# Attention outputs of layer two computed feature-major for head pairs, with the first weight tile loaded and split earlier

**Profiler page.** How to read it: one execution, slowest core, us unless ns; L and a number is a source line. 1 busy time by engine, 2 the same in 40 slices (tenths; PEclk the granted TensorE clock), 3 DMA queues, 4 the chain that set the end, 5 groups by cost and what they waited for, 6 DMA issues and landing times.

```text
span 2169.5 us, 25483 instructions
## 1 busy us (share of the span) xinstructions
PE 2090.3 (96%) x9839; PEld 1715.9 (79%) x9839; DVE 795.9 (37%) x1241; ACT 492.6 (23%) x944; POOL 1502.6 (69%) x801
## 2 busy tenths in 40 slices
PE   7999999999999989999999999999998989999997
PEld 5888888888877677888888887787887767888886
DVE  4342222211436444222221032864356335555301
ACT  5122111111335332211111034133101133222101
POOL 7787777788866321777778777544587866777775
PEclk9999999999999998999999999999999989999998
DMA  4232333333222100333333322111232222222332
GB/s 159 85 97 92 97 97 97 102 99 101 88 83 69 49 21 30 102 97 97 97 103 98 97 91 88 65 62 45 65 96 87 93 78 80 96 96 96 101 94 78
DMA packets 67556, 187.87 MB, mean 87 GB/s; under 512 B 6905, under 2 KB 20497, under 8 KB 67473
## 3 DMA queue, kind: packets, MB, share of 16 engines
q1 hardware_dynamic: 66272, 184.08, 26.8%
q10 hardware_dynamic: 1200, 2.63, 0.4%
HBM read 184.59 MB, written 2.10 MB: 86 GB/s over the span
## 4 chain that ended last, share of the span: by engine, by line
PE 92%; DVE 4%; ACT 2%; POOL 1%; DMA 1%; issue 1%; SPq 0%; POOLq 0%; DVEq 0%; ACTq 0%
PE stream_bank L838 28%; PE stream_bank L839 28%; PE stream_bank L840 28%; PE stream_bank L1109 1%; PE work_bank L1134 1%; PE work_bank L1452 1%; PE work_bank L832 1%; DVE s_arena L2567 0%; PE work_bank L1411 0%; POOL s_ring_low L736 0%; PE work_bank L1346 0%; PE work_bank L820 0%; DMA s_ring<-in_w_even 0%; POOL s_ring_high L734 0%; DVE s_arena L2594 0%
## 5 line engine op out<-in xcount | busy, mean ns | idle before, releaser
L734 POOL TENSOR_TENSOR s_ring_high<-s_ring,s_zero 128x1024 fp32r<-128x1024 f32 (+2 forms) x362 | 656.6, 1814 | 612.0 <-DMA s_ring<-in_w_up 164.7
L736 POOL TENSOR_TENSOR s_ring_low<-s_ring,s_ring_high 128x1024 fp32r<-128x1024 f32 (+2 forms) x362 | 829.7, 2292 | 28.4
L838 PE MATMUL stream_bank<-s_hn,s_ring_high 128*128 128x512 f32 x1704 | 671.8, 394 | 9.7 <-DVE s_hn L2028 7.0
L840 PE MATMUL stream_bank<-s_hn,s_ring_low 128*128 128x512 f32 x1704 | 666.3, 391 | 0.0
L839 PE MATMUL stream_bank<-s_hn,s_ring_high 128*128 128x512 f32 x1704 | 666.2, 391 | 0.0
L838 PEld LDWEIGHTS stream_bank<-s_hn,s_ring_high 128*128 128x128 f32 x1704 | 321.4, 189 | 82.0 <-issue 8.7
L840 PEld LDWEIGHTS stream_bank<-s_hn,s_ring_low 128*128 128x128 f32 x1704 | 321.1, 188 | 68.6
L839 PEld LDWEIGHTS stream_bank<-s_hn,s_ring_high 128*128 128x128 f32 x1704 | 321.5, 189 | 66.3
L838 PE MATMUL stream_bank<-s_act,s_ring_high 128*128 128x512 f32 x528 | 205.4, 389 | 0.0
L839 PE MATMUL stream_bank<-s_act,s_ring_high 128*128 128x512 f32 x528 | 205.4, 389 | 0.0
L840 PE MATMUL stream_bank<-s_act,s_ring_low 128*128 128x512 f32 x528 | 205.4, 389 | 0.0
(11 more groups left out here) (400 smaller groups left out, 2315.1 us busy)
## 6 DMA issues: line engine op xcount, KB each, us to landing
s_ring<-in_w_up SPq DMA_DIRECT2D x132, 512.0 KB, 3.5
s_ring<-in_w_down SPq DMA_DIRECT2D x24, 512.0 KB, 3.5
s_ring<-in_w_merge SPq DMA_DIRECT2D x24, 512.0 KB, 3.5
s_ring<-in_w_down SPq DMA_DIRECT2D x24, 448.0 KB, 3.3
s_ring<-in_w_ple SPq DMA_DIRECT2D x20, 512.0 KB, 3.5
s_ring<-in_w_even SPq DMA_DIRECT2D x16, 512.0 KB, 3.5
s_ring<-in_w_odd SPq DMA_DIRECT2D x13, 512.0 KB, 3.5
s_ring<-in_w_gla SPq DMA_DIRECT2D x13, 512.0 KB, 3.3
```

The source lines that it names most:

```text
L734: nc.gpsimd.tensor_tensor(hi, ring[:, s, 0:n], zero[:].to_broadcast([P, n]), ALU.add).then_inc(w_high, 1)
L736: nc.gpsimd.tensor_tensor(ring_low[:, s, 0:n], ring[:, s, 0:n], hi.bitcast(F32), ALU.subtract).then_inc(split_ready[s], 1)
L838: nc.tensor.matmul(o, w(0), x(0), start=start, stop=False)
L840: return nc.tensor.matmul(o, w(1), x(0), start=False, stop=stop)
```

**Starting point.**

| what | value |
|---|---|
| median of the timed runs | 2177.55 us |
| the profiled execution's own time, its span | 2171.21 us, 2169.5 us |
| TensorE busy | 2090.3 us (96% of the span) |
| VectorE, ScalarE, GpSimd busy | 795.9, 492.6, 1502.6 us |
| chain that ended last | TensorE 92%, VectorE 4%, ScalarE 2% |
| mean granted TensorE clock | 0.982 |
| attention output products (L1134), 160 instructions | 748.7 to 846.1 us |
| turning of the attention outputs (L1204), 64 instructions | 835.7 to 850.4 us |
| TensorE waiting for the first split weights (L736) | 15.2 us |

**Computes.**

```python
def causal_block_attention(q, k, v):            # 8 heads, 96 features in q and k, 64 in v, 512 tokens
    ...
        s = jnp.where(k_idx[None, :] <= q_idx[:, None], s, -jnp.inf)
        pr = jax.nn.softmax(s, axis=-1).astype(v.dtype)
        return jnp.einsum('bhqk,bkhv->bqhv', pr, v)

def odd_mixer(hn, positions, ...):
    z = hn @ w_in
    ...
    y_c = latent_attention(q_lat, kv_lat, k_pe, ...)                     # 512 features: 8 heads x 64
    h_m = mlstm_chunkwise(...)                                           # recurrent, 4 heads x 128
    y_d = jax.nn.sigmoid(mo) * rmsnorm(h_m, g_mh).reshape(bsz, seq, MLSTM_HEADS * MLSTM_V)
    return jnp.concatenate([y_c, y_d], axis=-1) @ w_out
```

**Patch.**

1. The attention outputs are made for two heads at once (`pair_out`, at n = 2, 4, 6 and within `odd_out`). The stationary operand is now v (128 keys x 64 features), the moving one the turned probabilities, 512, 384, 256 and 128 query columns wide for the four key blocks. The even head writes partitions 0 to 63, the odd head 64 to 127, and their instructions alternate. `head_out` and `turn_out` are gone.
2. The reciprocals of the softmax sums (`pair_shares`) are spread over 64 partitions and turned to rows by eight products with the identity for each pair; ScalarE copies them to SBUF and VectorE multiplies the pair's output with them.
3. The turned probabilities are kept by key block, the odd head's in space of `k_t`; ScalarE copies the first part and VectorE the other two. TensorE now waits for all three parts of a head's probabilities before it turns the first.
4. The recurrent heads are turned after the last head's probabilities, gate projection halves are spread over six heads, and `odd_out` takes its inputs in the order 0, 1, 2, 4, 5, 6, 7, 3, with the last pair after the third.
5. The first four weight tiles are loaded in turn with the parts of x, and the first tile is split in two halves, the first product waiting for the first half only.

```diff
+KEY_PARTS = (((0, 0), (0, 1), (0, 2), (0, 3)), ((1, 1), (1, 2), (1, 3), (3, 3)), ((2, 2), (2, 3)))
+PAIR_AT = {2: 0, 4: 1, 6: 2}
...
-    if n == 6:
-        return [("hy", h) for h in range(MLSTM_HEADS)]
-    if n == 7:
-        return [("y", j) for j in range(3)]
     return []
 
 
-MO_HALVES = {0: [(1, 0)], 1: [(1, 1)], 2: [(2, 0), (2, 1)], 3: [(3, 0)], 4: [(3, 1)]}
+MO_HALVES = {0: [(1, 0)], 1: [(1, 1)], 2: [(2, 0)], 3: [(2, 1)], 4: [(3, 0)], 5: [(3, 1)]}
...
-        if n:
-            order.append(("out", n - 1))
+        if n in PAIR_AT:
+            order += [("row", PAIR_AT[n]), ("pair", PAIR_AT[n])]
         order += beside_head(n) + [("turned", 3 * n + part) for part in range(3)]
-    return order + [("out", MLA_HEADS - 1), ("y", 3)]
+    return order + [("hy", h) for h in range(MLSTM_HEADS)] + [("row", 3), ("pair", 3)]
...
+        pair_rows = (inter, mq)
+
+        def pair_row(j):
+
+            return pair_rows[j // 2][:, j % 2, :]
+
+        def prob_keys(head, key):
+
+            if head % 2:
+                return (k_t[:, 0:2, 0:256], k_t[:, 0:3, 256:384], k_t[:, 2:4, 0:128], k_t[:, 3, 256:384])[key]
+            lo, n = ((0, 4), (4, 3), (8, 2), (7, 1))[key]
+            return probT[:, lo * P:(lo + n) * P]
+
+        def prob_part(head, part):
+
+            if head % 2:
+                return (k_t[:, 0:2, 0:256], k_t[:, 0:4, 256:384], k_t[:, 2:4, 0:128])[part]
+            return (probT[:, 0:4 * P], probT[:, 4 * P:8 * P], probT[:, 8 * P:10 * P])[part]
+
+        def shaped(v, like):
+
+            return v if len(like.shape) == 2 else v.rearrange("p (a b) -> p a b", a=like.shape[1])
...
+                for to, src in pieces(q):
+                    sp.dma_start(to, src).then_inc(slot_loaded[q], 16)
             for name, units, _, _ in STAGES:
                 u0, g, _ = base[name]
-                u = u0
+                u = max(u0, SLOTS)
...
-            for u in range(SLOTS):
+            pool.wait_ge(slot_loaded[0], loaded[0])
+            for half in range(2):
+                cut = slice(512 * half, 512 * half + 512)
+                hi = ring_high[:, 0, cut]
+                nc.gpsimd.tensor_tensor(hi, ring[:, 0, cut], zero[:].to_broadcast([P, 512]), ALU.add).then_inc(*((w_high, 1) if half else (first_high, 1)))
+                pool.wait_ge(*((w_high, 1) if half else (first_high, 1)))
+                nc.gpsimd.tensor_tensor(ring_low[:, 0, cut], ring[:, 0, cut], hi.bitcast(F32), ALU.subtract).then_inc(
+                    *((split_ready[0], 1) if half else (first_half, 1)))
+            for u in range(1, SLOTS):
                 split(u, D)
...
+                    if u + i == 0 and k == 0:
+                        pe.wait_ge(first_half, 1)
+                    else:
+                        wait_unit(pe, u + i)
...
             def head_turned(head):
 
-                for part, (lo, tiles) in enumerate(PROB_PARTS):
+                for part in range(3):
+                    stream.wait_done(pe, AG["scores", 3 * head + part])
+                for part, blocks in enumerate(KEY_PARTS):
                     m = AW["turned", 3 * head + part]
                     work.wait_free(pe, m)
-                    stream.wait_done(pe, AG["scores", 3 * head + part])
-                    for j in range(sum(tiles) + len(tiles)):
-                        mm = nc.tensor.transpose(work.bank(m)[:, j * P:(j + 1) * P], prob[:, head % 2, lo + j * P:lo + (j + 1) * P], ident[:])
+                    for o, (key, i) in enumerate(blocks):
+                        at = PROB_AT[i] + key * P
+                        mm = nc.tensor.transpose(work.bank(m)[:, o * P:(o + 1) * P], prob[:, head % 2, at:at + P], ident[:])
                     mm.then_inc(work.full[m % BANKS], 1)
 
-            def head_out(head):
-
-                m = AW["out", head]
+            def pair_out(j):
+
+                m = AW["row", j]
                 work.wait_free(pe, m)
-                for part in range(3):
-                    work.wait_done(pe, AW["turned", 3 * head + part])
+                pe.wait_ge(rden_ready, j + 1)
                 for i in range(NT):
-                    for j in range(i + 1):
-                        at = PROB_AT[i] + j * P
-                        mm = nc.tensor.matmul(work.bank(m)[:, i * 64:i * 64 + 64], probT[:, at:at + P],
-                                              v_m[:, j, head * 64:head * 64 + 64], start=(j == 0), stop=(j == i))
+                    for e in range(2):
+                        c = NT * (2 * j + e) + i
+                        mm = nc.tensor.matmul(work.bank(m)[64 * e:64 * e + 64, i * P:(i + 1) * P], rden[:, c:c + 1].to_broadcast([P, 64]),
+                                              ident[:], start=True, stop=True)
+                mm.then_inc(work.full[m % BANKS], 1)
+                m = AW["pair", j]
+                work.wait_free(pe, m)
+                for head in (2 * j, 2 * j + 1):
+                    for part in range(3):
+                        work.wait_done(pe, AW["turned", 3 * head + part])
+                for key in range(NT):
+                    for e in range(2):
+                        head = 2 * j + e
+                        x = prob_keys(head, key)
+                        mm = nc.tensor.matmul(shaped(work.bank(m)[64 * e:64 * e + 64, key * P:T], x), v_m[:, key, head * 64:head * 64 + 64], x,
+                                              start=(key == 0), stop=(key == NT - 1))
                 mm.then_inc(work.full[m % BANKS], 1)
...
-            def turn_out(j):
-
-                m = AW["y", j]
-                work.wait_free(pe, m)
-                for e in range(2):
-                    head = 2 * j + e
-                    work.wait_done(pe, AW["out", head])
-                    for t in range(NT):
-                        mm = nc.tensor.matmul(work.bank(m)[64 * e:64 * e + 64, t * P:(t + 1) * P], k_t[:, t, head * 96:head * 96 + 64], ident[:],
-                                              start=True, stop=True)
-                mm.then_inc(work.full[m % BANKS], 1)
...
-                    if n:
-                        head_out(n - 1)
+                    if n in PAIR_AT:
+                        pair_out(PAIR_AT[n])
...
-                    if n == 6:
-                        pe.wait_ge(hv_ready, NT)
-                        for h in range(MLSTM_HEADS):
-                            turn_chunk("hy", h, hv)
-                    if n == 7:
-                        for j in range(3):
-                            turn_out(j)
                     for c, half in MO_HALVES.get(n, []):
                         mo_half(c, half)
                     head_turned(n)
+                pe.wait_ge(hv_ready, NT)
+                for h in range(MLSTM_HEADS):
+                    turn_chunk("hy", h, hv)
 
             def odd_out():
                 u, g, _ = base["odd_out"]
 
                 def wait_y(k):
-                    work.wait_done(pe, AW["hy", k - 4] if k >= 4 else AW["y", k])
-
-                order = [4, 5, 6, 7, 0, 1, 2, 3]
-                together(u, g, 2, y_in, wait_y, order, {1: lambda: head_out(MLA_HEADS - 1), 3: lambda: turn_out(3)})
+                    if k < 3:
+                        pe.wait_ge(y_low_made, k + 1)
+                    else:
+                        work.wait_done(pe, AW["hy", k - 4] if k >= 4 else AW["pair", k])
+
+                order = [0, 1, 2, 4, 5, 6, 7, 3]
+                together(u, g, 2, y_in, wait_y, order, {2: lambda: pair_out(3)})
                 features(u + 2, g + 2, 6, y_in, order)
...
+                    if head >= 2 and part == 0:
+                        work.wait_full(scalar, AW["turned", 3 * (head - 2) + 2])
...
+            def take_row_of(j):
+
+                m = AW["row", j]
                 work.wait_full(scalar, m)
-                if name == "hy":
-                    scalar.wait_ge(hy_made, n + 1)
-                nc.scalar.activation(y[:, 0, to, :], work.bank(m)[:], ACT.Copy, **scale).then_inc(y_high, 1)
+                if j == 0:
+                    for a in range(2):
+                        work.wait_done(scalar, AW["state", 2 * (NT - 2) + a])
+                nc.scalar.activation(pair_row(j), work.bank(m)[:], ACT.Copy).then_inc(work.done[m % BANKS], 1)
+
+            def pair_high(j):
+
+                if j < 3:
+                    work.wait_done(scalar, AW["pair", j])
+                else:
+                    scalar.wait_ge(pair_made, 1)
+                nc.scalar.activation(y[:, 0, j, :], pair_row(j) if j < 3 else work.bank(AW["pair", j])[:], ACT.Copy).then_inc(y_high, 1)
+
+            def hy_high(h):
+
+                scalar.wait_ge(hy_made, h + 1)
+                nc.scalar.activation(y[:, 0, 4 + h, :], work.bank(AW["hy", h])[:], ACT.Copy, scale=gains[:, 2 + h:3 + h]).then_inc(y_high, 1)
...
+                    if n in PAIR_AT:
+                        take_row_of(PAIR_AT[n])
...
+                    take_turned(n)
                     if n == 5:
+                        mo_gate(3)
```

(158 more changed lines are left out.)

**After the run.** Run time went down by 1.0%.

The kernel after takes 2152.77 us (median of four runs, 2150.99 to 2154.57), the kernel before 2177.44 us: a ratio of 0.9899, 95% interval 0.9885 to 0.9913, or 24.7 us less.

The account below looks back on a forecast made before the run. The prediction took TensorE, 96% busy, to bound the kernel nearly everywhere. Its terms summed as 6 + 10 + 3 = 19 us less, 2158 us; it predicted 2157 us, range 2146 to 2168.

Parts of the forecast that it names:

- The forecast's ground: Whole kernel: TensorE bounds it nearly everywhere, 96% busy and 92% of the chain.
- The start: Kernel start: weight tile 0 lands near 7 us, first product starts near 9.3 instead of 15.18 us; about 6 us less.
- The pair products: Attention outputs: alternating halves at 0.51 ns a column, 3.7 us a pair, 15 instead of 25 us; 10 us less.
- The rival rate: Attention outputs: halves don't overlap, 1.04 ns a column, 7.5 us a pair, 5 us more; slower by over 0.3%: 0.03.
- Order, waits and clock: End of attention stage: fewer DVE waits, recurrent turning last, give back some 4 us, less new waits; 3 us in the sum.
- The last pair's chain: Output projection: new waits on row copy, multiply, high, low, each about 0.7 us, may take back 1 or 2 us.

**Why the prediction was right, and which terms it sized wrongly.**

**The main cause.** The gain is TensorE's time in the attention stage, here the stretch from the first turning of q to the last product of the output projection: 167.1 us before and 144.9 us after, 22.2 us less, where the whole kernel became 24.7 us faster. It has two halves of nearly one size, and the start is a third, small part. The new order of the stage alone made the kernel 12.4 us faster (2163.04 against 2175.39 us) and the stage 11.4 us shorter (155.7 instead of 167.1 us). The attention outputs for two heads at once, with the turned probabilities kept for them by key block, took another 10.8 us off the stage (155.7 to 144.9 us with the whole change). The earlier first tile alone made the kernel 4.4 us faster (2170.79 against 2175.18 us, just within the noise). The three add up to 27.6 us. No run separates the 2.9 us over the total from noise, and no run has the pair products alone: by the totals 24.7 - 12.4 - 4.4 = 7.9 us are left for them.

**TensorE sets the time.** The forecast's ground, a TensorE that is busy 96% of the span, held: 20.3 of the 22.2 us that the stage became shorter are TensorE's busy time, with the other engines' work nearly unchanged (VectorE 77.6 and 77.9 us, ScalarE 55.0 and 56.7 us).

**The start: 6 us forecast, 4.4 us measured.** The first product did come at 9.38 us (9.3 us forecast). The step that was mis-sized is "From there the stage is TensorE-bound, so about 6 us stay": GpSimd, whose queue is in order, splits the fifth tile only after the constant tables have landed (30.45 us), and TensorE, now ahead, waited 1.2 us for it; with the start alone it waited 1.4 us. That wait didn't exist before, because TensorE came there later. In the profiled kernel after 4.6 us were left at 611 us and 3.0 us at the start of the attention stage: between 645 and 660 us, with TensorE busy throughout, the granted clock was 0.77 instead of 0.90.

**The pair products: 10 us forecast, 10.8 us measured.** The forecast took the rate of instructions that alternate between two 64-column halves from the recurrent products (0.51 ns a column) and came to 3.7 us a pair, against 25 us for all the old outputs and their turning. Both sides were a little high, since a duration holds the tail of the last instruction: measured from start to start a pair takes 3.24 us, and two heads' outputs and their turning took 5.87 us, so the four pairs save 10.5 us at full clock. The mechanism holds: issued one head after the other, the same products take 4.85 us. That the stage shows 10.8 us is in part chance, for it is 12.7 us less of busy time, some of it from a clock of 0.98 instead of 0.96, and 1.8 us more of idle time.

**The rival rate was wrong.** Without overlap the forecast had the pairs cost 7.5 us each, 5 us more than before in all. With the heads one after the other a pair takes 4.85 us and still beats the old way. The rate of 1.04 ns a column came from the duration of two instructions that use the whole array, 1.07 us for 1024 columns, which holds the tail of the last one; from start to start they take 0.91 us. The nearer row was the turning of the old outputs, two 64-column halves one after the other: 1.58 us for 2048 columns, 0.77 ns each, which gives 5.5 us a pair, no more than the old way cost. Of the 6.4 us that alternating saves TensorE in four pairs, only 2.7 us reached the stage in the profiled execution (TensorE idled 1.7 us less and had a clock of 0.99 instead of 0.98), and none the total (ratios to the kernel before of 0.9902 and 0.9899).

**Order, waits and clock: 3 us forecast, 11.4 us measured.** This is the term that was mis-sized most: the sum of 6 + 10 + 3 us had the kernel at 2158 us (2157 us was forecast), and by what the three parts measured this one alone was 8.4 us too small. That the measured time lies well inside the range doesn't bear this term out. The forecast looked at one window of 20 us, with a clock of 0.64, and gave back 4 us of it, less 1 or 2 us for new waits. The kind of effect was right, its extent wrong. In the whole stage the mean granted clock was 0.91, and as it has two levels, 1.2 and 2.4 GHz, that is 2 x 0.09 x 167 = 30 us at the lower one; with the new order alone 0.96, or 12.5 us; with the whole change 0.98, or 6 us. In the kernel before the clock was at half from 783 to 790, from 810.5 to 827.5 and from 831 to 837.8 us. The second and longest of these began within a wait of TensorE of 3.54 us that comes from VectorE: sums for the recurrent heads stood before the maxima of the next head's scores, ScalarE's exponentials waited for those, a copy stood behind the exponentials, and TensorE needed the bank that the copy frees. Right behind it stood a second tie: VectorE waited 4.17 us for the recurrent heads' factors and scaled with them for 2.50 us before it copied head 5's turned probabilities, which TensorE's next outputs need. The new order does the sums before the copies for the head before, puts a piece of the gate projection beside head 5, takes the factors one head later and scales behind that head's copies; TensorE then ran from 797 to 815 us without a gap at full clock. Over the stage it had 3.7 us less idle time, and the same 879 products took 7.6 us less.

**What triggers the fall is not settled.** With 3.66 us of transposes of no use in the 3.54 us wait, the clock stayed at 1.00 from 812 to 819 us instead of 0.50, but head 5's outputs started no earlier: TensorE now waited 3.16 us for VectorE's copies, the clock fell within that wait, and the kernel was 8.1 us slower in its runs (2183.32 against 2175.18 us), for a reason that no run shows. So a wait went with the fall in both places, and working through the first one gained nothing while VectorE's order stood. In the kernel after with the gate projection's halves put back, a wait of 2.3 us returned and the stage became 3.4 us longer, but the clock stayed at 0.98. It is the order as a whole that was shown to give the 11.4 us; no single wait was shown to cost them, and how they divide among the moved pieces stays open.

**The last pair's chain: 1 to 2 us of waiting forecast, none found.** In the output projection TensorE doesn't wait for the last pair; it waits 1.96 us before it, for VectorE's scaled recurrent heads.

**What to carry to other kernels.**

Where a stage has waits on TensorE, look at its granted clock over the whole stage before a price is put on them: here an order with 3.7 us less waiting gave 11.4 us, because the same products ran at full clock for longer. Keeping TensorE busy through a wait holds the clock for a while, but it wins nothing if the next product waits for another engine all the same; it is that engine's order that has to change. When outputs have 64 features, make them the stationary side, write two heads to the two halves of the partitions and alternate between them; that gives the layout for the next projection without turning it, and the products overlap. Here the layout saved 1.0 us a pair without the overlap and 2.6 us with it, by TensorE's rows; the overlap alone didn't show in the total.

**What the runs showed of the hardware beyond expectation.**

The part of the program behind the stage is the same in all kernels and took 1280.9 us in the profiled execution of the kernel before, 1289.4 us in that of the kernel after, and 1279.7 to 1291.0 us in the others. That is why the two profiled spans differ by only 16.7 us where the medians differ by 24.7 us, and why an edit worth 3 us can't be read from the total of a few runs.

The clock also fell where TensorE was never idle. In a stretch that holds, among full products, some with 40 rows or only one, first the kernel after, then the kernel before:

```profile
645.00:660.00 15.00, 15.00 (x46) 8.46 (x45) 10.89 (x15) 1.84 (x3) 9.00 (x4) 0.77 0.10 38
```

```profile
645.00:660.00 15.00, 15.00 (x55) 9.19 (x54) 8.46 (x10) 1.85 (x3) 12.24 (x6) 0.90 0.24 75
```

TensorE is busy for all 15.00 us in both, with a clock of 0.77 and 0.90. In the kernel after the half clock begins among the products with one row: the second two of them, at 650.77 us, took 1.86 us where the first two took 1.02 us. In the runs with the old start the clock was 0.89 to 0.92 here. In those with the earlier start it was 0.77 too, but for the one that came here only 1.2 us ahead of the kernel before (gate projection halves put back), with 0.89. Why a start some 4 us earlier goes with a lower clock 640 us later isn't shown. And waits of similar length had different ends: after 2.86 us of waiting at 737 us the kernel after went on at full clock, after 2.63 us at 749 us its next products were at half clock.
